# A fifth expert slot in the second layer of a two-layer MoE backbone

### What is the reference?

```python
def step(acc, blk):                      # routed experts, by blocks of one expert
    toks, ws, e = blk
    yb = swiglu(x_pad[toks], wg[e], wu[e], wd[e]) * ws[:, None].astype(xf.dtype)
    return acc.at[toks].add(yb), None

def moe(h, w_r, b_r, wg, wu, wd, swg, swu, swd):
    eidx, w = route(h, w_r, b_r)
    return swiglu(h, swg, swu, swd) + routed_experts(h, eidx, w, wg, wu, wd)

x = x + sx[5] * moe(hx.reshape(B * L, D), *moe_w).reshape(B, L, D)   # layer two
return rmsnorm(x, norm_final)
```

### What does the change do?

Layer two has five slots. The fifth slot's gate and up weights take 4096 words per partition over the diagonals (which move there) and part of `bc`; its down weights take the two context tiles of `X`. The item for the fifth slot is loaded before the first gathers. The shared expert's partial product has another scratch buffer, the last rows land in other spent buffers, and the overflow branch waits for what it overwrites.

```diff
-EXPERT_SLOTS = 4
+EXPERT_SLOTS = (4, 5)
...
-SPENT = [(UNIT_OF[l][NE - 4] + 1, UNIT_OF[l][NE - 3] + 1) for l in range(DEPTH)]
+SPENT = [[UNIT_OF[l][max(x for x in range(1, NE + 1) if x % EXPERT_SLOTS[l] == u) - 1] + 1 for u in range(3)]
+         for l in range(DEPTH)]
...
         X = top.take(NT, D)
+        fifth_at = top.at
+        diag = top.take(2, 4, P)
         bc = top.take(2, 3, D)
...
-        DN = r.take(EXPERT_SLOTS, 2 * D)
+        DN = r.take(EXPERT_SLOTS[0], 2 * D)
+        expert_gu = [WS[:, u, :] for u in range(EXPERT_SLOTS[0])] + [arena[:, fifth_at:fifth_at + KC * 512]]
+        expert_dn = [DN[:, u, :] for u in range(EXPERT_SLOTS[0])] + [X[:, 0:2, :].rearrange("p a n -> p (a n)")]
+        shared_part = pw.rearrange("p t a e -> p (t a e)")
...
-        late_rows = [[[bc[:, 0, 0:2, :], bc[:, 1, 0:2, :], xg[:, turned[0]:turned[1] + 1:turned[1] - turned[0], :], spent_d[0]]],
-                     [[bc[:, 0, 0:2, :], bc[:, 1, 0:2, :], spent_w[0][:, 0], spent_w[0][:, 1]],
-                      [spent_w[1][:, 0], spent_w[1][:, 1], spent_d[0], spent_d[1]]]]
+        late_rows = [[[bc[:, 0, 0:2, :], bc[:, 1, 0:2, :], turned_rows[0], spent_d]],
+                     [[bc[:, 1, 0:2, :], spent_w[0][:, 0], spent_w[0][:, 1], turned_rows[1]],
+                      [spent_w[1][:, 0], spent_w[1][:, 1], spent_w[2][:, 0], spent_w[2][:, 1]]]]
...
-                        tmp = mod_row[:, 0, :]
+                        tmp = shared_part
...
                 def load_gate_up(q):
 
-                    u = (q + 1) % EXPERT_SLOTS
-                    if q == STATIC:
+                    u = (q + 1) % EXPERT_SLOTS[l]
+                    before = q - EXPERT_SLOTS[l]
+                    if before == -1:
                         ring.wait_full(pool, f"sh_gu_{l}", tiles - 1)
+                    elif before >= 0:
+                        pool.wait_ge(E["gu_full", l], UNIT_OF[l][before] + 1)
                     else:
-                        pool.wait_ge(E["gu_full", l], UNIT_OF[l][q - EXPERT_SLOTS] + 1)
+                        for k in range(len(bcast_uses("1bg"))):
+                            ring.wait_read(pool, "bcast_1bg", k)
...
+                for q in range(STATIC, EXPERT_SLOTS[l] - 1):
+                    load_gate_up(q)
+                    load_down(q)
                 gather(0)
                 gather(1)
                 gather(2)
-                load_gate_up(STATIC)
-                load_down(STATIC)
+                load_gate_up(EXPERT_SLOTS[l] - 1)
+                load_down(EXPERT_SLOTS[l] - 1)
                 gather(3)
...
                         early_rows_stored()
                         late_load(0, 0)
+                        if l:
+                            pool.wait_ge(E["gu_full", l], SPENT[l][0])
                         late_load(0, 1)
...
                 else:
-                    pool.wait_ge(E["gu_full", l], SPENT[l][0])
                     late_load(0, 2)
+                    pool.wait_ge(E["xT_full", l], len(units))
                     late_load(0, 3)
                     pool.wait_ge(E["gu_full", l], SPENT[l][1])
                     late_load(1, 0)
                     late_load(1, 1)
-                    pool.wait_ge(E["y_full", l], SPENT[l][0])
+                    pool.wait_ge(E["gu_full", l], SPENT[l][2])
                     late_load(1, 2)
-                    pool.wait_ge(E["y_full", l], SPENT[l][1])
                     late_load(1, 3)
```

More of the change, by code:

```diff
@@ L86, in reloads, with loads @@
 def reloads(l, item):
-    return (NE - item % EXPERT_SLOTS) // EXPERT_SLOTS * l + item // EXPERT_SLOTS
+    def loads(l, u, last):
+        return sum(1 for x in range(STATIC + 1, last + 1) if x % EXPERT_SLOTS[l] == u)
+    u = item % EXPERT_SLOTS[l]
+    return loads(l, u, item) + (loads(0, u, NE) if l else 0)
 def place_tables():
@@ L426, in build @@
         top = Region(0)
-        WS = top.take(EXPERT_SLOTS, KC * 512)
+        WS = top.take(EXPERT_SLOTS[0], KC * 512)
         spare_at = top.at - KC * 512
         X = top.take(NT, D)
+        fifth_at = top.at
+        diag = top.take(2, 4, P)
         bc = top.take(2, 3, D)
@@ L454, in build @@
         router_b2 = top.take(DEPTH, NE)
-        diag = top.take(2, 4, P)
         mod_row = diag.rearrange("p a b c -> p a (b c)")
@@ L506, in build @@
         zero_rows = bc[:, 0, 0, :]
-        spent_w = [WS[:, u, :].rearrange("p (a k d) -> p a k d", a=2, k=2) for u in (1, 2)]
-        spent_d = [DN[:, u, :].rearrange("p (k d) -> p k d", k=2) for u in (1, 2)]
-        turned = sorted((len(UNITS[0]) - k) % XG for k in (1, 3))
-        late_rows = [[[bc[:, 0, 0:2, :], bc[:, 1, 0:2, :], xg[:, turned[0]:turned[1] + 1:turned[1] - turned[0], :], spent_d[0]]],
-                     [[bc[:, 0, 0:2, :], bc[:, 1, 0:2, :], spent_w[0][:, 0], spent_w[0][:, 1]],
-                      [spent_w[1][:, 0], spent_w[1][:, 1], spent_d[0], spent_d[1]]]]
+        spent_w = [WS[:, u, :].rearrange("p (a k d) -> p a k d", a=2, k=2) for u in range(3)]
+        spent_d = DN[:, 1, :].rearrange("p (k d) -> p k d", k=2)
+        turned = [sorted((len(units) - k) % XG for k in (1, 3)) for units in UNITS]
+        turned_rows = [xg[:, a:b + 1:b - a, :] for a, b in turned]
+        late_rows = [[[bc[:, 0, 0:2, :], bc[:, 1, 0:2, :], turned_rows[0], spent_d]],
+                     [[bc[:, 1, 0:2, :], spent_w[0][:, 0], spent_w[0][:, 1], turned_rows[1]],
+                      [spent_w[1][:, 0], spent_w[1][:, 1], spent_w[2][:, 0], spent_w[2][:, 1]]]]
         r = Region(phase_at)
@@ L742, in build @@
         E = {}
-        for i in range(EXPERT_SLOTS):
+        for i in range(EXPERT_SLOTS[1]):
             for nme in ("gu_in", "dn_in", "gu_next", "dn_next"):
-                E[nme, i] = sem(f"{nme}_{i}")
+                if i <= STATIC or nme in ("gu_next", "dn_next"):
+                    E[nme, i] = sem(f"{nme}_{i}")
         for l in range(DEPTH):
@@ L1117, in gate_up @@
             def gate_up(dst, left, u, signal):
-                w = WS[:, u, :].rearrange("p (a c n) -> p a c n", a=2, c=KC)
+                w = expert_gu[u].rearrange("p (a c n) -> p a c n", a=2, c=KC)
                 products(dst, [(left(c), w[:, :, c, :]) for c in range(KC)], signal)
             def gate_up_pair(dst, x, slots2, signal):
-                w = [WS[:, u, :].rearrange("p (a c n) -> p a c n", a=2, c=KC) for u in slots2]
+                w = [expert_gu[u].rearrange("p (a c n) -> p a c n", a=2, c=KC) for u in slots2]
                 for c in range(KC):
@@ L1133, in down @@
             def down(dst, half, i, u, signal):
-                w = DN[:, u, :].rearrange("p (c n) -> p c n", c=2)
+                w = expert_dn[u].rearrange("p (c n) -> p c n", c=2)
                 products(dst, [(actT[:, i, c * P:(c + 1) * P], w[:, c, half * 512:(half + 1) * 512])
@@ L1138, in down_pair @@
             def down_pair(dst, half, i, slots2, signal):
-                w = [DN[:, u, :].rearrange("p (c n) -> p c n", c=2) for u in slots2]
+                w = [expert_dn[u].rearrange("p (c n) -> p c n", c=2) for u in slots2]
                 for c in range(2):
@@ L1255, in down_of @@
                         item = q + j + 1
-                        if item < EXPERT_SLOTS:
+                        if item <= STATIC:
                             pe.wait_ge(E["dn_in", item], (l + 1) * 16)
                         else:
-                            pe.wait_ge(E["dn_next", item % EXPERT_SLOTS], reloads(l, item) * 16)
+                            pe.wait_ge(E["dn_next", item % EXPERT_SLOTS[l]], reloads(l, item) * 16)
                     for half in range(2):
@@ L1262, in down_of @@
                         if n == 1:
-                            down(ps[:, 5 + half, :], half, v % 2, (q + 1) % EXPERT_SLOTS, signal)
+                            down(ps[:, 5 + half, :], half, v % 2, (q + 1) % EXPERT_SLOTS[l], signal)
                         else:
-                            down_pair(ps[:, 5 + half, :], half, v % 2, [(q + 1 + j) % EXPERT_SLOTS for j in range(2)], signal)
+                            down_pair(ps[:, 5 + half, :], half, v % 2, [(q + 1 + j) % EXPERT_SLOTS[l] for j in range(2)], signal)
                 def step(v):
@@ L1272, in step @@
                         item = q + j + 1
-                        if item < EXPERT_SLOTS:
+                        if item <= STATIC:
                             pe.wait_ge(E["gu_in", item], (l + 1) * 32)
                         else:
-                            pe.wait_ge(E["gu_next", item % EXPERT_SLOTS], reloads(l, item) * 32)
+                            pe.wait_ge(E["gu_next", item % EXPERT_SLOTS[l]], reloads(l, item) * 32)
                     at_least(pe, E["act_done", l], v - 1)
                     if n == 1:
-                        gate_up(ps[:, 2 + i, :], lambda c: xgT[:, i, c * P:(c + 1) * P], (q + 1) % EXPERT_SLOTS, E["gu_full", l])
+                        gate_up(ps[:, 2 + i, :], lambda c: xgT[:, i, c * P:(c + 1) * P], (q + 1) % EXPERT_SLOTS[l], E["gu_full", l])
```

(39 more changed lines are left out.)

### What does the profiler show before the change?

The page is one execution under the profiler, slowest core; times in us unless marked ns, Lnnn a source line. Parts: engine busy times, 40 slices in busy tenths (PEclk is TensorE's granted clock), DMA queues, the critical chain, the costliest instruction groups (busy, mean ns, idle before and its releaser), DMA issues.

```text
span 2286.6 us, 20144 instructions
## 1 busy us (share of the span) xinstructions
PE 2033.0 (89%) x7273; PEld 947.9 (41%) x7273; DVE 656.2 (29%) x1736; ACT 421.2 (18%) x875; POOL 592.7 (26%) x606
## 2 busy tenths in 40 slices
PE   5999999989889999999998788976879999878884
PEld 2663544444444444444443243433434444333331
DVE  4224220253372122221221253145441111111114
ACT  2210011330101121121121111143111122111111
POOL 2000000000003454554444100000024555455542
PEclk9999999999989999999999899988889999999997
DMA  9325322260427999999999755161448999999995
GB/s 321 145 70 193 113 73 74 74 220 10 169 88 262 363 420 418 411 405 396 391 389 395 294 189 230 55 214 69 163 190 320 396 396 406 371 419 410 408 384 208
DMA packets 136918, 601.41 MB, mean 263 GB/s; under 512 B 22990, under 2 KB 23801, under 8 KB 83760
## 3 DMA queue, kind: packets, MB, share of 16 engines
q0 software_dynamic: 86464, 478.13, 52.4%
q1 hardware_dynamic: 46992, 118.57, 14.1%
q10 hardware_dynamic: 3360, 3.37, 0.5%
HBM read 579.36 MB, written 61.34 MB: 280 GB/s over the span
## 4 chain that ended last, share of the span: by engine, by line
PE 71%; DMA 17%; DVE 7%; ACT 2%; issue 2%; POOL 1%; POOLq 0%; DVEq 0%; SPq 0%; ACTq 0%
PE ps L842 49%; DMA arena<-in_exp_w_up,arena 13%; PE ps L1125 10%; PE ps L1142 4%; PE ps L1245 3%; PE ps L869 3%; PE ps L849 2%; DMA arena<-y_rows 2%; DMA arena<-in_w_ada 1%; DMA arena<-in_da_w_in 1%; DVE arena L2366 1%; PE ps L1233 0%; POOL arena L2565 0%; ACT arena L1449 0%; ACT arena L1390 0%
## 5 line engine op out<-in xcount | busy, mean ns | idle before, releaser
L842 PE MATMUL ps<-arena 128*128 128x512 f32 (+4 forms) x3186 | 1304.9, 570 | 55.6 <-DMA arena<-in_hy_freq 13.6
L842 PEld LDWEIGHTS ps<-arena 128*128 128x128 f32 (+1 forms) x3186 | 606.5, 206 | 645.9 <-issue 577.2
L1125 PE MATMUL ps<-arena 128*64 128x512 f32 x1280 | 307.9, 637 | 69.7 <-DMA arena<-in_exp_w_up,arena 69.7
L2232 DVE SCALAR_TENSOR_TENSOR arena<-ps,arena 128x256 f32<-128x256 f32 x88 | 59.1, 671 | 628.0 <-ACT arena L1617 628.0
L2412 POOL DMA_INDIRECT arena<-in_exp_w_gate,arena x122 | 123.3, 1011 | 397.4 <-PE ps L1125 208.4
L2460 POOL DMA_DIRECT2D h_rows<-arena x6 | 3.2, 538 | 801.3 <-DVE arena L1772 801.3
L1125 PEld LDWEIGHTS ps<-arena 128*64 128x64 f32 x1280 | 104.2, 146 | 246.6 <-issue 246.6
L1449 ACT ACTIVATE arena<-ps 128x512 f32<-128x512 f32 (+3 forms) x185 | 98.7, 546 | 443.0 <-PE ps L842 262.9
L1617 ACT ACTIVATE arena<-ps 128x256 f32<-128x256 f32 x88 | 34.0, 387 | 659.2 <-PE ps L1125 352.9
L849 PE MATMUL ps<-arena 128*128 128x128 f32 x531 | 95.5, 296 | 63.8 <-DVE arena L2355 19.8
L2225 DVE COPY arena<-ps 128x512 f32<-128x512 f32 x88 | 60.9, 692 | 302.9 <-PE ps L842 167.3
(11 more groups left out here) (231 smaller groups left out, 943.1 us busy)
## 6 DMA issues: line engine op xcount, KB each, us to landing
arena<-in_w_ada SPq DMA_DIRECT2D x24, 2048.0 KB, 9.1
arena<-y_rows POOLq DMA_DIRECT2D x24, 1024.0 KB, 9.2
arena<-in_ab_w_in SPq DMA_DIRECT2D x9, 2048.0 KB, 9.2
y_rows<-arena POOLq DMA_DIRECT2D x3, 4096.0 KB, 20.3
arena<-in_da_w_in SPq DMA_DIRECT2D x6, 2048.0 KB, 20.8
arena<-in_ab_w_out SPq DMA_DIRECT2D x3, 2048.0 KB, 7.9
arena<-in_exp_w_gate SPq DMA_DIRECT2D x6, 1024.0 KB, 19.8
arena<-in_exp_w_up SPq DMA_DIRECT2D x6, 1024.0 KB, 21.8
```

The lines of the kernel that those rows point to most:

```text
L842: mm = nc.tensor.matmul(dst, l, r, start=(i == 0), stop=(i == last))
L1125: mm = nc.tensor.matmul(dst[j * HALF_SLOTS:(j + 1) * HALF_SLOTS, :], x[:, c * P + j * HALF_SLOTS:c * P + (j + 1) * HALF_SLOTS], w[j][:, :, ...
L2232: V.scalar_tensor_tensor(out=act_chunks(act[:, i, :]), in0=pairs_of(ps[:, 2 + i, ED:2 * ED]), scalar=slot_w[:, v:v + 1], in1=pairs_of(gsil ...
```

### What were the times without the change?

| | before |
|---|---|
| median of 3 runs | 2288.55 us (2286.88 to 2291.18) |
| the profiled execution | 2288.94 us, its span 2286.6 us |
| TensorE matmul busy | 2033.0 us (89%) |
| VectorE, ScalarE, GpSimd busy | 656.2, 421.2, 592.7 us |
| software DMA queue | 478.13 MB, 52.4% of 16 engines' span |
| chain that ended last | PE 71%, DMA 17%, DVE 7% |

### What was predicted before the run?

The prediction took layer two's paired experts to be bound by DMA, with TensorE setting the pace until about 1950 us. 2288.55 - 8.1 = 2280.4 us, perhaps slightly less with deeper queues, so 2280.0 us, range 2275.0 to 2285.5.

### What happened to the run time?

Change in run time: -0.29%.

| | before | after |
|---|---|---|
| median | 2291.29 us (17 runs, 2286.88 to 2295.25) | 2284.49 us (17 runs, 2280.47 to 2289.93) |
| ratio | | 0.9971, 95% interval 0.9964 to 0.9978 |
| the profiled execution, its span | 2288.94 us, 2286.6 us | 2289.93 us, 2288.1 us |

The kernel became faster by 0.29%, 6.6 us (0.0029 times 2291.29); the interval reaches from 5.0 to 8.2 us, and the two medians differ by 6.8 us. The time before is 2291.29 us here, not the 2288.55 us of its first three runs.

The account below looks back on a forecast made before the run.

Parts of the forecast that it names:

- the paired stretch is bound by DMA: Layer two's paired experts, from about 1950 us: DMA share 1.01 at 414 GB/s, TensorE busy 39.5 of 50 us.
- every transfer then stands one expert further on: Layer two's expert loads go out when the fifth expert before is used, not the fourth, leaving DMA one expert less.
- 8.1 us for one expert: Saving in layer two's paired experts: products of every second unit stand 32.4 us apart, four experts, so 8.1 us each.
- perhaps a microsecond or two less if deeper queues close the last gaps: Possible extra gain beyond the sum of 2280.4 us, through deeper queues; the forecast was set at 2280.0 us.
- the extra expert fits into the gap ahead of the first gather: Layer two's start, 1667.55 to 1686.71 us: three transfers wanting about 8 us fit into idle DMA time.
- the new homes of the late rows: Late rows' buffers come free a little sooner, but their transfers queue on the same engines; counted as nothing.
- The rival: Early expert collides with static experts' transfers and first gather; longer queues add some 5 us: 2293 us; slower by over 0.2%: 0.06.

### Why was the prediction right, and where its sizes and reasons were off?

The main cause of the outcome: in layer two's paired experts the DMA engines are full (share 1.01, 414 GB/s) and TensorE waits for weights. The fifth slot lets one expert's 3 MB be moved ahead of that stretch, in time in which the engines had room: in the 36.7 us up to the first gather they moved 295 GB/s instead of 210, 3.1 MB more. With the five slots and all else of the change kept, but the loads issued at the old moments, the kernel took 2292.81 us against 2290.32 before, ratio 1.0011 (1.0000 to 1.0023); with the loads one expert further on it took 2284.49 against 2291.29, ratio 0.9971 (0.9964 to 0.9978). The gain of 6.6 us is that lead; nothing else in the change brought any.

- The prediction said that the paired stretch is bound by DMA. That held. When one expert's weights weren't fetched there, in the kernel before, it took 2282.60 us instead of 2290.32, ratio 0.9965 (0.9950 to 0.9980).
- It said that every transfer then stands one expert further on. That held too, and the trace shows where it pays: nothing until that stretch begins, 6.0 us at its first unit (18.0 us behind its predecessor before, 12.05 after), 6.8 us at the third-last unit. Two other traces with the old loading moments there (the one with five slots, and the kernel before with one later expert not fetched) had 16.9 and 16.5 us at that first unit, so 4.4 to 6.0 us is what the traces give for it.
- Its sum took 8.1 us for one expert, a quarter of the 32.4 us period of two paired units. This term was somewhat too large, as far as the figures can tell. The period also holds the units' gathers and stores, which the lead doesn't save. The weights alone are 3.15 MB, by estimate 7.6 us at 414 GB/s, and five unit intervals with one expert's weights left out were 7.3 us shorter. The change brought 6.8 us by the trace and 6.6 us by the runs, whose interval of 5.0 to 8.2 us just takes in the 8.1. The microsecond left is no more than what two traces with the same loading order differ by (1.3 us), and stays open.
- It said "perhaps a microsecond or two less if deeper queues close the last gaps". No such gain appeared: the period stayed at 32.3 us, and the share at 1.01.
- It said that the extra expert fits into the gap ahead of the first gather. It did, and the gather still landed in 3.9 us. But that gap isn't needed, though the prediction had counted on it: with the extra load sent behind the first three gathers the kernel took 2284.12 us against 2290.32, ratio 0.9975 (0.9965 to 0.9985). There the DMA engines moved 3.1 MB more between 1700 and 1750 us (349 GB/s instead of 287), where they also had room. Later places weren't tried.
- It counted nothing for the new homes of the late rows. That held: with them and without the lead nothing was gained, and from the third-last unit to GpSimd's sums it took 63.15 us against 63.41.
- The rival, a collision with the loads at the layer's start and longer queues that delay gathers, would have ended at 2293 us. Nothing of it is seen: the first gather landed after 3.92 us (4.09 before), and TensorE's waits for gathers of `h_rows` were 1.9 us after and 2.2 us before.

The predicted 2280.0 us started from 2288.55, the median of three runs; seventeen gave 2291.29. From there the same 8.55 us would have led to 2282.7, beside 2284.49 measured. The measured time lies 1 us inside the upper end of the predicted range, 2285.5; 2.7 us of the 4.5 us between forecast and result come from that start, the rest from the size of the gain.

The Trainium skill, "Perfetto Trace Analysis", section "Identifying Performance Opportunities", reads a gap that repeats on the engine that should be saturated as a possible sign that memory for the next tile ran out. Here the fifth buffer removed 5.3 of 53.0 us of such waits (the kernel with five slots and the old loading moments had 50.9 us), once, and the repeating gap stayed, since it was a matter of bytes.

### What carries over to other kernels?

In this DMA-bound stretch one more buffer was worth about the transfer time of what it let the kernel load ahead of the stretch, once: 3 MB and some 7 us, however many experts follow. Price such a buffer by the bytes of the prefetched thing alone, not by the period of the loop, which carries other traffic. The early transfer needs room on the DMA engines before the stretch; both places tried here served alike. Before comparing a stage in two traces, align them at an event at its start, as the whole spans of two executions can hide the gain: here 8.2 us arose ahead of the layer, and the gain in it was 6.8 us.

### What did the runs show of the hardware?

A transfer can take long to land while the DMA engines are mostly idle. In the changed kernel the store issued at 2217.15 took 19.2 us to land, about 10 us of it with a DMA share of 0.3 or less, and all eight reads of the rows of y waited for it. (The 16 stores from 1960 us up to it took 24.7 us in the median, most of them beside full engines.) The DMA view of the changed kernel, 2217 to 2240 us in 40 slices, share in tenths and GB/s:

```profile
DMA  9599989999832222221129299972111110009589
GB/s 370 200 370 427 385 356 399 456 427 449 342 114 100 86 86 85 85 85 71 57 85 271 85 442 427 427 313 86 64 43 57 50 50 29 28 28 214 142 342 413
```

Shares of 0.1 and 0.2 amount to two or three of 16 engines' full work. Whether a few engines were behind or all worked a little, the rows don't tell. The stretch of 2215 to 2240 us had a share of 0.61 (230 GB/s) after and 0.85 (333 GB/s) before, yet from the third-last unit to GpSimd's sums both took about the same (63.15 and 63.41 us). In the kernel that leaves that store out the end of the reads still thinned out in a like way. The same view of that kernel, 2224 to 2256 us:

```profile
DMA  1579999899999999999989999998999731000000
GB/s 72 154 246 430 430 399 481 379 430 430 389 471 389 430 451 389 471 389 430 461 369 481 389 430 420 410 481 358 430 404 394 312 138 82 41 41 20 31 0 0
```

The trace doesn't name the engines, so whether some are late, which and why, stays open. The Trainium skill, "DMA: Bandwidth & Descriptors", section "Why a DMA increments its semaphore by 16 and not by 1", says that up to 16 engines finish a transfer independently and that only the full count means the data is there. By that rule a wait lasts as long as the last engine. A share of 0.1 to 0.2 over the last microseconds ahead of a landing agrees with it, but doesn't prove it.

The granted clock also differed between two executions of the same work: 24 products took 5.42 us at 1.00 (2.4 GHz) in one and 8.18 us at a mean of 0.65 in the other, which began them at 0.50 (1.2 GHz, from 461 to 467 us). TensorE had been idle just as long ahead of them, 3.6 us in both.
